# Moving the first gate stage behind the second down-projection in a two-layer hybrid decoder trunk

### What does this kernel compute?

```python
y = jnp.concatenate([out_a, out_b, out_c, out_d], axis=-1) @ w_out[i]
x = x + rms_norm(y, post_mix_norm[i])

u = causal_dwconv(rms_norm(x, pre_ffn_norm[i]) @ w_up[i], ffn_conv_w[i], ffn_conv_b[i])
g, val = jnp.split(u, 2, axis=-1)
f = (jax.nn.gelu(g) * val) @ w_down[i]
x = x + rms_norm(f, post_ffn_norm[i])

gate = jax.nn.sigmoid(rms_norm(x, pe_gate_norm[i]) @ w_pe_gate[i])
x = x + gate * (p[i] @ w_pe_proj[i])
```

### What was edited?

The gate of tile 0 no longer stands between `U` and `D` of tile 1 but behind that `D`. Norm `h` of tile 3 writes its eight chunks in steps 0 to 3 of `D` of tile 1 (before: from the last step of `D` of tile 0 into the first three of `U` of tile 1). Norm `g` of tile 0 computes its root in step 4 of `D` of tile 1 and writes its chunks in steps 4 to 7 (before: in steps 11 and 12 to 19 of `U` of tile 1). Norm `n` of tile 0, which exists in the first layer only, goes from `D` of tile 1 to `D` of tile 3 (squares and sums) and to the first two steps of the gate of tile 1 (root and chunks). The residual of tile 1's feed-forward is placed relative to the end of `D` of tile 1, so it now falls under the gate of tile 0 and no longer under `U` of tile 2. One load of `p` is issued later.

```diff
--- before.py
+++ after.py
@@ -732,7 +732,7 @@
 
 
         STEPS = [("O", t, db) for t in range(NT) for db in range(4)]
-        for kind, t in (("U", 0), ("D", 0), ("U", 1), ("G", 0), ("D", 1), ("U", 2), ("D", 2), ("U", 3), ("D", 3), ("G", 1), ("G", 2), ("G", 3)):
+        for kind, t in (("U", 0), ("D", 0), ("U", 1), ("D", 1), ("G", 0), ("U", 2), ("D", 2), ("U", 3), ("D", 3), ("G", 1), ("G", 2), ("G", 3)):
             STEPS += [(kind, t, i) for i in range(NJ if kind == "U" else 8)]
 
         STEPS += [("end", 0, i) for i in range(2)]
@@ -753,7 +753,7 @@
                 place(RESID, n0 + 4 + c // 2 if t < NT - 1 else STEP_OF["U", 0, 1 + 2 * c], ("o", t, c))
             place(RSY, n0 + 4, ("o", t))
 
-        for t, q0, r0, h0, per in ((0, ("O", 1, 2), ("O", 2, 2), ("O", 2, 3), 2), (1, ("O", 2, 2), ("O", 3, 2), ("D", 0, 0), 4), (2, ("U", 0, 6), ("D", 0, 2), ("D", 0, 3), 2), (3, ("D", 0, 2), ("D", 0, 7), ("D", 0, 7), 2)):
+        for t, q0, r0, h0, per in ((0, ("O", 1, 2), ("O", 2, 2), ("O", 2, 3), 2), (1, ("O", 2, 2), ("O", 3, 2), ("D", 0, 0), 4), (2, ("U", 0, 6), ("D", 0, 2), ("D", 0, 3), 2), (3, ("D", 0, 2), ("D", 0, 7), ("D", 1, 0), 2)):
             for c in range(8):
                 q = STEP_OF[q0] + (c if q0[0] == "U" else c // 2)
                 place(XSQ, q, ("h", t, c))
@@ -766,10 +766,10 @@
                 place(RESID, n0 + 1 + c, ("f", t, c))
                 place(XSQ, n0 + 3 + c, ("g", t, c))
                 place(XSTAT, n0 + 4 + c, ("g", t, c))
-                place(HOUT, STEP_OF["D", t + 1, 0] + c if t in (1, 2) else n0 + 12 + (c // 2 if t == 3 else c), ("g", t, c))
+                place(HOUT, STEP_OF["D", 1, 4] + c // 2 if t == 0 else STEP_OF["D", t + 1, 0] + c if t < 3 else n0 + 12 + c // 2, ("g", t, c))
             place(RSY, n0, ("f", t))
-            place(RSX, n0 + 11, ("g", t))
-        for t, q0, s0, r0, h0, per in ((0, ("D", 1, 0), ("D", 1, 1), ("D", 1, 5), ("D", 1, 6), 4), (1, ("G", 2, 4), ("G", 2, 5), ("G", 3, 1), ("G", 3, 2), 2), (2, ("G", 3, 2), ("G", 3, 3), ("G", 3, 7), ("end", 0, 0), 8), (3, ("end", 0, 0), ("end", 0, 0), ("end", 0, 1), ("end", 0, 1), 8)):
+            place(RSX, n0 + 11 if t > 0 else STEP_OF["D", 1, 4], ("g", t))
+        for t, q0, s0, r0, h0, per in ((0, ("D", 3, 2), ("D", 3, 3), ("G", 1, 0), ("G", 1, 0), 4), (1, ("G", 2, 4), ("G", 2, 5), ("G", 3, 1), ("G", 3, 2), 2), (2, ("G", 3, 2), ("G", 3, 3), ("G", 3, 7), ("end", 0, 0), 8), (3, ("end", 0, 0), ("end", 0, 0), ("end", 0, 1), ("end", 0, 1), 8)):
             for c in range(8):
                 place(XSQ, STEP_OF[q0] + (c // 2 if t < 3 else 0), ("n", t, c))
                 place(XSTAT, STEP_OF[s0] + (c // 2 if t < 3 else 0), ("n", t, c))
@@ -780,7 +780,7 @@
         YCHAIN = [(l, grp, t) for l in range(L) for grp in "of" for t in range(NT)]
         XCHAIN = []
         for l in range(L):
-            XCHAIN += [(l, kind, t) for kind, t in (("h", 0), ("h", 1), ("h", 2), ("h", 3), ("g", 0), ("n", 0), ("g", 1), ("g", 2), ("g", 3), ("n", 1), ("n", 2), ("n", 3)) if kind != "n" or l + 1 < L]
+            XCHAIN += [(l, kind, t) for kind, t in (("h", 0), ("h", 1), ("h", 2), ("h", 3), ("g", 0), ("g", 1), ("g", 2), ("n", 0), ("g", 3), ("n", 1), ("n", 2), ("n", 3)) if kind != "n" or l + 1 < L]
         TAPS = [(l,) + step for l in range(L) for step in STEPS if step[0] in "UG"]
         TAP_AT = {key: i % 3 for i, key in enumerate(TAPS)}
         TAP_BEFORE = {TAPS[i]: TAPS[i - 3] for i in range(3, len(TAPS))}
@@ -1926,7 +1926,7 @@
                     e.dma_start(out=wpj, in_=w_proj_d[l].rearrange("(k p) n -> p k n", p=128)).then_inc(*ld_pj.tick16(l))
                     pool_ptile(e, l, 0)
                     pool_ptile(e, l, 1)
-                if (kind, t, i) == ("D", 1, 0):
+                if (kind, t, i) == ("U", 2, 8):
                     pool_ptile(e, l, 2)
                 if (kind, t, i) == ("G", 2, 1):
                     pool_ptile(e, l, 3)
```

### What did one profiled run look like?

The page is one execution under the profiler, slowest core; times in us unless marked ns, Lnnn a source line. Parts: engine busy times, 40 slices in busy tenths (PEclk is TensorE's granted clock), DMA queues, the critical chain, the costliest instruction groups (busy, mean ns, idle before and its releaser), DMA issues.

```text
span 2352.5 us, 40624 instructions; the slowest of 8 cores (2339.0 to 2352.5 us)
## 1 busy us (share of the span) xinstructions
PE 2128.1 (90%) x11344; PEld 992.8 (42%) x11344; DVE 1400.1 (60%) x2121; ACT 1417.7 (60%) x2234; POOL 958.9 (41%) x979
## 2 busy tenths in 40 slices
PE   4889888889899999999889898888899999999997
PEld 2534444434344444444345444444344443444443
DVE  4665626563875837566666563465458677374746
ACT  4647676886664637363454676778866465373623
POOL 3451403344762616262616333124376363161622
PEclk9999999999999999999999999999999999999999
DMA  7525353822264454443543345355214644544426
GB/s 175 135 39 91 61 80 59 124 75 81 89 175 137 141 164 148 140 147 114 150 140 59 57 72 90 59 91 95 94 41 146 172 143 150 159 144 142 137 84 192
DMA packets 68674, 270.12 MB, mean 115 GB/s; under 512 B 8336, under 2 KB 10128, under 8 KB 64816
## 3 DMA queue, kind: packets, MB, share of 16 engines
q1 hardware_dynamic: 55456, 210.30, 28.1%
q0 software_dynamic: 13008, 57.22, 16.5%
HBM read 305.83 MB, written 57.67 MB: 155 GB/s over the span
## 4 chain that ended last, share of the span: by engine, by line
PE 57%; issue 12%; POOL 10%; ACT 9%; DVE 7%; DMA 4%; SPq 0%; ACTq 0%; POOLq 0%; DVEq 0%
PE psp L1092 13%; PE psp L1102 11%; PE psp L903 6%; POOL yt L1866 6%; PE psp L922 5%; PE psp L972 4%; ACT P L1185 3%; PE psp L825 3%; PE psp L840 3%; POOL fT L1879 3%; PE psp L862 3%; PE psp L1113 2%; DVE tap L1700 2%; PE psp L1081 1%; DMA wgs<-wgt_s 1%
## 5 line engine op out<-in xcount | busy, mean ns | idle before, releaser
L1092 PE MATMUL psp<-hT_sb,wups 128*128 128x512 bf16 x2816 | 630.2, 380 | 24.3 <-DVE tap L1702 14.7
L1185 ACT ACTIVATE P<-psp 128x1024 bf16<-128x1024 f32 x480 | 415.9, 893 | 149.4 <-PE psp L903 77.1
L1092 PEld LDWEIGHTS psp<-hT_sb,wups 128*128 128x128 bf16 x2816 | 271.0, 98 | 369.0 <-issue 54.9
L1102 PE MATMUL psp<-fT,wdns 128*128 128x512 bf16 x1408 | 314.5, 379 | 10.2 <-DMA wdns<-wdn_s 6.6
L1700 DVE SCALAR_TENSOR_TENSOR tap<-psp,pv_sb,tap 128x511 f32<-128x511 f32 x352 | 262.6, 746 | 75.8 <-ACT tap L1400 63.0
L1400 ACT ACTIVATE tap<-psp,pv_sb 128x512 f32<-128x512 f32 x352 | 269.1, 775 | 37.0 <-PE psp L1092 34.4
L1702 DVE SCALAR_TENSOR_TENSOR tap<-psp,pv_sb,tap 128x510 f32<-128x510 f32 x352 | 263.3, 748 | 38.4 <-DVE tap L1700 2.3
L1326 ACT ACTIVATE sq<-psp 128x512 bf16<-128x512 f32 x128 | 76.1, 596 | 290.4 <-PE psp L1102 260.3
L1879 POOL TENSOR_TENSOR fT<-tap 128x512 bf16<-128x512 f32 x176 | 225.9, 1285 | 56.9 <-ACT tap L1405 49.0
L1692 DVE TENSOR_SCALAR yt<-psp,pv_sb 128x512 f32<-128x512 f32 x96 | 71.9, 749 | 276.6 <-ACT sq L1326 276.6
L1866 POOL TENSOR_TENSOR yt<-yt,rsY 128x512 f32<-128x512 f32 x128 | 169.9, 1333 | 117.8 <-ACT rsY L1331 117.8
(11 more groups left out here) (187 smaller groups left out, 3076.7 us busy)
## 6 DMA issues: line engine op xcount, KB each, us to landing
wups<-wup_s SPq DMA_DIRECT2D x176, 512.0 KB, 3.3
wdns<-wdn_s SPq DMA_DIRECT2D x64, 704.0 KB, 4.6
wup_s<-w_up POOLq DMA_DIRECT2D x44, 512.0 KB, 8.6
wgs<-wgt_s SPq DMA_DIRECT2D x32, 512.0 KB, 5.0
wdn_s<-w_down POOLq DMA_DIRECT2D x16, 704.0 KB, 12.8
ws<-w_in POOLq DMA_DIRECT2D x40, 256.0 KB, 7.0
xst<-xT SPq DMA_DIRECT2D x16, 512.0 KB, 11.8
x<-xT SPq DMA_DIRECT2D x4, 2048.0 KB, 9.6
```

What stands on the lines that cost most here:

```text
L1092: i = e.matmul(pair[:, gi, :], lhsT=wups[n % 3][:, kc, gi, :], rhs=hT[:, kc, sl(t)], start=kc == 0, stop=kc == 7)
L1102: i = e.matmul(bank, lhsT=wdns[n % 2][:, j, :], rhs=fT[:, j, :], start=j == 0, stop=j == NJ - 1)
L1185: e.activation(out=p_slot(st)[:, :, c0:512], in_=PS.of("s", l, *st)[:, :, c0:512], func=AF.Exp, scale=0.125 if st[0] == "a" else DSCALE).t ...
```

### What were the times without the change?

| what | before |
|---|---|
| median of the runs | 2356.18 us |
| profiled execution, its own time | 2354.06 us |
| its span on the slowest core (core 5) | 2352.5 us |
| TensorE matmul busy | 2128.1 us (90%) |
| VectorE busy | 1400.1 us (60%) |
| ScalarE busy | 1417.7 us (60%) |
| GpSimd busy | 958.9 us (41%) |
| granted TensorE clock, mean of core 5 | 0.989 |
| order of the first layer's stages, from 739.7 us | U of tile 1, G of tile 0, D of tile 1, U of tile 2, D of tile 2, U of tile 3, D of tile 3 |

### Faster or slower?

Run time stayed within half a per cent, up by 0.39%.

The changed kernel is slower: its time is 1.0039 times that of before (95% interval 1.0027 to 1.0050), about 9 us. Some executions of either kernel show one die at a lower clock and are some per cent longer, and only the others are compared here: 2361 to 2369 us now, 2353 to 2361 us before. The profiled execution took 2360.95 us against 2354.06.

A forecast was written before the change was run, and what follows sets the result against it. TensorE was taken to bound the kernel almost alone where the change acts. About 3 us saved a layer, 6 in both, less 1 to 2 us for norm n, gave net about 5 us: 2350 us predicted, range 2342 to 2358.

The forecast's parts named there:

- parts for the moved gate: Stretches U, G and D around the moved gate: 3.7 + 2.5 - 0.8 - 1.5 - 1, about 3 us saved a layer.
- price for norm n: Gate of tile 1, first layer: eight chunks, 5.5 us on VectorE, of which 1 to 2 us charged to TensorE.
- U of tile 1, without the chunks of norms h and g, becomes like U of tile 3, 3.7 us less: U of tile 1, each layer: VectorE loses these chunks, so the stage falls from 85.1 to 81.4 us.
- U of tile 2 gains 2.5 us from GpSimd's residuals: U of tile 2, each layer: residuals alternating with fT leave, most running under G; 2.5 us less.
- D of tile 1 waits 0.84 us for the last fT: D of tile 1, each layer: following U directly, it waits for the last fT, giving back 0.84 us.
- G of tile 0 gives back 2.5 us, for its late chunks and for the table work: G of tile 0, each layer: about 1.5 us for chunks 6 and 7, perhaps 1 for root's table work and residuals.
- The way to the other side: Gates of tiles 1 and 0: full chunk delay, late-chunk stalls and squares awaiting GpSimd, ending near 2361 us; no separate chance.
- hides behind the residuals: Gate of tile 1, first layer: norm n's chunk time beyond the 1 to 2 us charged to TensorE was claimed hidden.

### Why was the prediction wrong?

The forecast was a saving of about 5 us; measured were 9 us more. Its parts for the moved gate came out nearly as forecast, and its price for norm n, 1 to 2 us, was wrong by a factor of about ten.

- **U of tile 1, without the chunks of norms h and g, becomes like U of tile 3, 3.7 us less.** Right in kind, too small: 85.1 to 79.6 us in the first layer and 85.0 to 79.4 in the second.
- **U of tile 2 gains 2.5 us from GpSimd's residuals.** Right in the first layer, too small in the second: 2.7 and 3.5 us.
- **D of tile 1 waits 0.84 us for the last fT.** Right: 0.84 us.
- **G of tile 0 gives back 2.5 us, for its late chunks and for the table work.** Right in kind, too small: 4.8 us in each layer. The late chunks cost TensorE 1.26 us of waiting (0.97 and 0.29). The rest is mostly ScalarE. Its timeline and TensorE's in the changed kernel, G of tile 0 in the first layer, slowest core:

```profile
863.46 1.28 ACT L1380 ACT_TABLE_LOAD   x1 [2.90 <-PE psp L1113]
...
865.37 1.28 ACT L1329 ACT_TABLE_LOAD   x1
...
868.00 1.28 ACT L1380 ACT_TABLE_LOAD   x1
869.30 1.09 ACT L1380 ACTIVATE tap<-psp 128x512 f32<-128x512 f32 x2
```
```profile
862.29 0.38 PE L1113 MATMUL psp<-hT_sb,wgs 128*128 128x512 bf16 x1 [0.97 <-DVE hT_sb L1686]
862.95 0.38 PE L1113 MATMUL psp<-hT_sb,wgs 128*128 128x512 bf16 x1 [0.29 <-DVE hT_sb L1686]
...
866.48 1.89 PE L1113 MATMUL psp<-hT_sb,wgs 128*128 128x512 bf16 x8 [0.33 <-DVE tap L1708]
...
871.00 2.80 PE L1113 MATMUL psp<-hT_sb,wgs 128*128 128x512 bf16 x8 [2.21 <-DVE tap L1708]
```

The root of the feed-forward's norm falls between the first and the second tanh and makes ScalarE change tables: three loads of 1.28 us. Before the change that root stood under U of tile 2. VectorE waits for the tanh, TensorE for VectorE (2.21 us). On this core the eight matmuls after it take 2.80 us in place of 1.89, at a lower clock (0.93 over the stage, which takes 24.5 us); so it was on one more core, while the other six kept 1.00 and took 23.1 us with the same wait. Of the 4.8 us, 1.1 us are only moved here: five matmuls of sums of squares at 0.22 us, which stood in U of tile 2.
- **The way to the other side: norm n's chunks delay the gate of tile 1 in full, the gate of tile 0 stalls, and the kernel ends near 2361 us.** This is the side that came, but not at its price: the chunks in full are 5.5 us by the forecast, and the stage grew by 13.3 us in the mean of the cores. The gate of tile 0 waited only 1.26 us for its late chunks, and U of tiles 1 and 2 gained more than was forecast, so that the time came within a few us of 2361 is luck.
- **Norm n's eight chunks are 5.5 us on VectorE, of which TensorE feels 1 to 2 us.** This step failed. The gate of tile 1 in the first layer grew from 20.3 to 34.0 us on the slowest core (33.6 in the mean), and with norm n moved alone, the gate left where it was, the kernel was 1.0081 times as slow as before (1.0052 to 1.0110). The price of 0.68 us a chunk was read from U of tile 2, where GpSimd was idle; under the gate it runs the residual, and seven of the eight chunks cost 1.75 us each. With GpSimd held until the chunks were written, four of them took 2.74 us again, in place of 5.76 and 6.76. The rows of before already showed such a price in the place the chunks moved to: under the same residual, the gate's sum into x took up to 1.81 us, against 0.69 before the residual began (VectorE, gate of tile 1, kernel before):

```profile
1132.82 0.69 DVE L1710 SCALAR_TENSOR_TENSOR x<-tap,x 128x512 f32<-128x512 f32 x1
...
1137.36 1.78 DVE L1710 SCALAR_TENSOR_TENSOR x<-tap,x 128x512 f32<-128x512 f32 x1
...
1143.59 1.81 DVE L1710 SCALAR_TENSOR_TENSOR x<-tap,x 128x512 f32<-128x512 f32 x1
```

So the main cause of the slowdown is the place of norm n's chunks: eight operations that exclude GpSimd's residual and are excluded by it, put in two bursts of four ahead of the gate's own operations. TensorE has two PSUM pairs to run ahead with, and waited 6.44 and 4.15 us; ahead of the first burst VectorE also stood 2.02 us for norm n's root. The waits then cost a second time: sixteen matmuls behind them ran at 1.2 GHz in place of 2.4. That is most of the 4.7 us by which TensorE's busy time grew, of the stage's 13.7 us; about 2.8 us of it lengthened the stage, an estimate from the four steps behind the second wait, which took 12.3 us against 9.5 before. Spreading the chunks over eight steps took the stage to 26.4 us, whether a core's clock stayed at 1.00 (one core) or fell to 0.94 (seven); finishing them under D of tile 3, where GpSimd is idle, took it to 22.9 us and the whole kernel back to the time of before (0.9998, interval 0.9985 to 1.0010).

The forecast's claim that the rest "hides behind the residuals" had the relation upside down: the residuals are what made the chunks dear. The Trainium skill states the rule, on the page "SBUF — State Buffer", section "SBUF: two separate sides": VectorE, with an instruction that reads two inputs from SBUF, and GpSimd, with one that reads SBUF, hold one pair of ports in turn, each for a whole instruction. The trace agrees in three places. The chunk (x and rsX, both in SBUF) rose from 0.75 to 1.75 us; the gate's sum (its two inputs both in SBUF) rose from 0.69 to 0.97 us and more; the gate's product, which reads one input from PSUM, stayed at 0.67 to 0.69 us throughout.

What stays open: by stages the variant with norm n under D of tile 3 should be about 3 us faster than before, which lies at the edge of its interval and isn't shown by its time. The spans of the eight cores, averaged over the executions behind these ratios, are 2347.1 us with it and 2348.7 us before, which hints at half of that and doesn't settle it.

### What carries over to other kernels?

Price an operation by the rows of the place it moves to, not of the place it comes from: here that means asking what GpSimd runs in those microseconds, and whether both read SBUF. A stage in which an engine looks half idle on average can have no room in its first steps, and work that is put there in a burst ahead of the stage's own operations makes TensorE wait for the queue and can cost it its clock as well. A stage with nothing on GpSimd and one short VectorE operation a step, as the down-projection here, is where such chunks belong.

### What was unexpected of the hardware?

VectorE's chunk and GpSimd's residual took strict turns: four chunks in 6.76 us are 1.69 us each, about one GpSimd operation (1.53 to 1.71 us). The first chunk of the eight, begun while GpSimd was between two operations, took 0.75 us. The clock did not follow from the length of a wait alone: after 6.44 us of idle time, eight matmuls took 3.57 us against 1.89, and after the next 4.15 us again 3.57; but behind the same wait of 2.21 us in G of tile 0 they took 2.80 us on the slowest core and 1.89, at a clock of 1.00, on others, and with the chunks spread a wait of 2.67 us left the clock at 1.00 on one core where 2.66 us lowered it on another.
